# Compact 64x64 chunks and four array tiles for the levels of a triangular inverse in a hybrid DeltaNet block

## What was changed

The inverse works on 64x64 pieces. The 128 rows hold, for each of four slots of 64 columns, the two diagonal 64x64 pieces of a 128x128 matrix, one in the upper and one in the lower 64 partitions; inv, inv_rhs and inv_lhs are 128x256 where they were 128x512 (the latter two had two buffers). Each product of a level is 8 matmuls of 64x64 weights and 64 columns, placed on four tiles of the array by tile_position, where it was 4 matmuls of 128x128 and 128 columns. The transposes of a level take two slots at once: 2 matmuls where there were 4; level 1 gets its transposed operand by such transposes too. A level is one piece where it was two halves. The sixth level computes the off-diagonal 64x64 piece; ScalarE and VectorE copy it into full triangles "fin", whose diagonal pieces VectorE has written behind level five, and four 128x128 transposes with two evacuations (fin_lhs) follow in "uw". GpSimd and ScalarE prepare compact masks at the start.

```diff
-inv = sb("inv", [P, HALF])
-inv_rhs = sb("inv_rhs", [P, 2, HALF])
-inv_lhs = sb("inv_lhs", [P, 2, HALF])
+inv = sb("inv", [P, 4 * CH])
+inv_rhs = sb("inv_rhs", [P, 4 * CH])
+inv_lhs = sb("inv_lhs", [P, 4 * CH])
+fin = sb("fin", [P, 2, HALF])
+fin_lhs = sb("fin_lhs", [P, HALF])
 beta_m = sb("beta_m", [P, SEQ])
 gam = sb("gam", [P, SEQ])
...
-def own(lv):
-    return m_own[:, lv - 1, :] if lv <= LEVELS else m_ge[:, :]
-def inv_at(h, lv):
-    return ((LEVELS + 1) * h + lv) % 2
-def inv_count(h, lv, half):
-    return 2 * ((LEVELS + 1) * h + lv - 1) + half + 1
+def rhs_count(h, lv):
+    return (LEVELS + 1) * h + lv + 1
+def own_half(p):
+    return slice(CH * p, CH * (p + 1))
+def slot(s):
+    return slice(CH * s, CH * (s + 1))
+def c3(ap):
+    return ap.rearrange("p (b n) -> p b n", n=CH)
+def bm4(mask, p=slice(0, P)):
+    return mask[p].unsqueeze(1).to_broadcast([mask[p].shape[0], 4, CH])
+def y_banks(p=slice(0, P)):
+    return ps[p, 2 * BANK:4 * BANK].rearrange("p (t n) -> p t n", t=2)[:, :, 2 * CH:4 * CH]\
+        .rearrange("p t (a n) -> p t a n", n=CH)
+def fin_cross(which, p):
+    return fin[own_half(p), which, :].rearrange("p (a t n) -> p t a n", t=2, n=P)[:, :, :, own_half(1 - p)]
 def halfc(half):
     return slice(half * HALF, (half + 1) * HALF)
...
+    pool_.memset(fin[:, :, :], 0.0).then_inc(S["own_done"], 1)
+    pool_.wait_ge(S["own_set"], 1 + 4 * LEVELS)
+    pool_.tensor_tensor(m_own[:, :, :], m_pair[:, :, 0:CH], m_pair[:, :, CH:P], ALU.add).then_inc(S["own_done"], 1)
+    pool_.wait_ge(S["mask_done"], 2 + LEVELS)
+    pool_.tensor_tensor(m_new[:, :, :], m_level[:, 1:LEVELS, 0:CH], m_level[:, 1:LEVELS, CH:P], ALU.add)\
+        .then_inc(S["own_done"], 1)
...
+    for which, mask in enumerate((m_ge, m_le)):
+        for p in range(2):
+            act.activation(m_tri[own_half(p), which, :], mask[own_half(p), own_half(p)], ACT.Copy)\
+                .then_inc(S["tri_done"], 1)
...
-        act.wait_ge(S["rhs_done"], inv_count(h, 1, 1))
-        act.activation(inv[:, :], bank(7), ACT.Copy).then_inc(S["y0_evac"], 1)
+        for p in range(2):
+            act.wait_ge(S["rhs_done"], rhs_count(h, 1) - 1 + p)
+            act.activation(c3(inv[own_half(p), :]), b3(bank(7)[own_half(p)])[:, :, own_half(p)], ACT.Copy)\
+                .then_inc(S["y0_evac"], 1)
     def pools_into_cat():
         act.wait_ge(S["cnt_done"], 2 * PG + 1)
...
-                for half in range(2):
-                    if step.endswith("a"):
-                        act.wait_ge(S["s_mm"], 2 * LEVELS * h + 2 * (lv - 1) + half + 1)
-                        act.activation(t1[:, quarter(half)], bank(2 + half)[:, quarter(0)], ACT.Copy,
-                                       scale=-1.0)\
-                            .then_inc(S["t1_evac"], 1)
+                if step.endswith("a"):
+                    act.wait_ge(S["s_mm"], LEVELS * h + lv)
+                    act.activation(t1[:, 0:4 * CH].rearrange("p (t n) -> p t n", t=2),
+                                   bank(2, 2).rearrange("p (t n) -> p t n", t=2)[:, :, 0:2 * CH], ACT.Copy,
+                                   scale=-1.0).then_inc(S["t1_evac"], 1)
+                elif lv == LEVELS:
+                    act.wait_ge(S["fin_dve"], 4 * h + 2)
+                    act.wait_ge(S["y_mm"], LEVELS * (h + 1))
+                    act.activation(fin_cross(0, 1), y_banks(own_half(1)), ACT.Copy).then_inc(S["fin_act"], 1)
                 if step == GATES_AT and h + 1 == HEADS:
                     act.wait_ge(S["dense_evac"], INDEX["z", HEADS - 1, 0] + 1)
                     act.activation(z_all[:, :, :], z_all[:, :, :], ACT.Silu).then_inc(S["z_silu"], 1)
...
+                act.wait_ge(S["fin_mm"], 2 * (h + 1))
+                act.activation(fin_lhs[:, quarter(1)], bank(5)[:, quarter(0)], ACT.Copy)\
+                    .then_inc(S["fin_act"], 1)
...
         dve.tensor_tensor(b3(start[:, :]), bm(ident[:, :], TT // 2), b3(b0), ALU.subtract)\
            .then_inc(S["x0_done"], 1)
-    def inverse_operand(kind, h, lv, half, src):
-        dst = inv_rhs if kind == "rhs_done" else inv_lhs
-        dve.tensor_tensor(b3(dst[:, inv_at(h, lv), quarter(half)]), b3(src), bm(own(lv), TT // 4), ALU.mult)\
-           .then_inc(S[kind], 1)
-    def transposed_operands(h, lv):
-        for half in range(2):
-            dve.wait_ge(S["xt_mm"], 2 * LEVELS * h + 2 * (lv - 2) + half + 1)
-            inverse_operand("lhs_done", h, lv, half, bank(4)[:, quarter(half)])
+    def transposed_operand(h, lv):
+        dve.wait_ge(S["xt_mm"], LEVELS * h + lv)
+        if lv < LEVELS:
+            dve.tensor_tensor(c3(inv_lhs[:, :]), c3(bank(4)[:, 0:4 * CH]), bm4(m_own[:, lv - 1, :]), ALU.mult)\
+               .then_inc(S["lhs_done"], 1)
+        else:
+            dve.tensor_tensor(b3(inv_lhs[:, :]), b3(bank(4)[:, 0:4 * CH]),
+                              m_tri[:, :, :].rearrange("p a n -> p (a n)").unsqueeze(1).to_broadcast([P, 2, P]),
+                              ALU.mult).then_inc(S["lhs_done"], 1)
     def first_operands(h):
-        dve.wait_ge(S["own_done"], 2 * LEVELS)
-        dve.wait_ge(S["x0_done"], h + 1)
+        dve.wait_ge(S["own_done"], 3)
+        dve.wait_ge(S["tri_done"], 4)
         if h:
-            dve.wait_ge(S["y_mm"], 2 * LEVELS * h)
-        for half in range(2):
-            inverse_operand("lhs_done", h, 1, half, start[:, quarter(half)])
+            dve.wait_ge(S["y_mm"], LEVELS * h)
         dve.wait_ge(S["x0T_mm"], h + 1)
-        for half in range(2):
-            inverse_operand("rhs_done", h, 1, half, bank(7)[:, quarter(half)])
+        for p in range(2):
+            dve.tensor_tensor(c3(inv_rhs[own_half(p), :]), b3(bank(7)[own_half(p)])[:, :, own_half(p)],
+                              bm4(m_own[:, 0, :], own_half(p)), ALU.mult).then_inc(S["rhs_done"], 1)
+    def final_diagonals(h):
+        for p in range(2):
+            src = c3(inv[own_half(p), :]).unsqueeze(1).to_broadcast([CH, 2, 4, CH])
+            mask = m_tri[own_half(p), :, :].unsqueeze(2).to_broadcast([CH, 2, 4, CH])
+            dst = fin[own_half(p), :, :].rearrange("p w (s n) -> p w s n", n=P)[:, :, :, own_half(p)]
+            dve.tensor_tensor(dst, src, mask, ALU.mult).then_inc(S["fin_dve"], 1)
     def chain(h, step):
         par = h % 2
...
                    .then_inc(S["qg_done"], 1)
             elif step.startswith("level"):
                 lv = int(step[5])
-                if step.endswith("c"):
-                    for half in range(2):
-                        n = 2 * LEVELS * h + 2 * (lv - 1) + half + 1
-                        dve.wait_ge(S["y_mm"], n)
-                        if lv == 1:
-                            dve.wait_ge(S["y0_evac"], h + 1)
-                        at = inv[:, quarter(half)]
-                        dve.copy_predicated(b3(at), bm(m_level[:, lv, :].bitcast(I16), TT // 4),
-                                            b3(bank(2 + half)[:, quarter(1)]))\
-                           .then_inc(S["y_upd"], 1)
-                        dve.wait_ge(S["y_upd"], n)
-                        inverse_operand("rhs_done", h, lv + 1, half, at)
-                elif lv > 1:
-                    transposed_operands(h, lv)
+                if step.endswith("a"):
+                    transposed_operand(h, lv)
+                elif lv < LEVELS:
+                    dve.wait_ge(S["y_mm"], LEVELS * h + lv)
+                    if lv == 1:
+                        dve.wait_ge(S["y0_evac"], 2 * (h + 1))
+                    dve.copy_predicated(inv[:, :].rearrange("p (a t n) -> p t a n", t=2, n=CH),
+                                        m_new[:, lv - 1, :].bitcast(I16).unsqueeze(1).unsqueeze(1)
+                                        .to_broadcast([P, 2, 2, CH]), y_banks()).then_inc(S["y_upd"], 1)
+                    dve.wait_ge(S["y_upd"], (LEVELS - 1) * h + lv)
+                    dve.tensor_tensor(c3(inv_rhs[:, :]), c3(inv[:, :]), bm4(m_own[:, lv, :]), ALU.mult)\
+                       .then_inc(S["rhs_done"], 1)
+                    if lv == LEVELS - 1:
+                        final_diagonals(h)
+                else:
+                    dve.wait_ge(S["fin_dve"], 4 * h + 2)
+                    dve.wait_ge(S["y_mm"], LEVELS * (h + 1))
+                    dve.tensor_copy(fin_cross(1, 0), y_banks(own_half(0))).then_inc(S["fin_dve"], 1)
                 if step == "level6a" and h + 1 < HEADS:
                     x0(h + 1)
                 if h + 1 < HEADS:
                     conv_taps(dve, h + 1, TAPS.get(step, ""), taken)
             elif step == "uw":
-                transposed_operands(h, LEVELS + 1)
+                dve.wait_ge(S["fin_mm"], 2 * h + 1)
+                dve.tensor_copy(fin_lhs[:, quarter(0)], bank(4)[:, quarter(0)]).then_inc(S["fin_dve"], 1)
                 if h + 1 < HEADS:
                     first_operands(h + 1)
                     prep(h + 1, "queries")
...
     for half in range(2):
```

(113 more changed lines are left out.)

## The computation

```python
D_MODEL = 1024; SEQ = 1024; CHUNK = 64; DN_HEADS = 4; DN_HEAD_DIM = 128

def chunk_gated_delta_rule(q, k, v, g, beta):      # q, k, v, g, beta in chunks of 64 tokens
    G = jnp.cumsum(g, axis=-1)
    ...
    gamma = jnp.exp(jnp.where(incl, diff, -jnp.inf))
    kk = jnp.einsum('bhnid,bhnjd->bhnij', k, k)
    a_mat = jnp.where(strict, kk * beta[..., :, None] * gamma, 0.0) + jnp.eye(CHUNK)
    rhs = jnp.concatenate([v * beta[..., None], k * (beta * eg)[..., None]], axis=-1)
    sol = lax.linalg.triangular_solve(a_mat, rhs, left_side=True, lower=True, unit_diagonal=True)
    ...
    S, o = scan over the chunks
    return o

def reference(x, ...):
    h = rmsnorm(x, norm1_w)
    proj = h @ w_in                                # q, k, v, z, b, a and the pooling columns
    o_a = gated_deltanet(...)                      # short conv, silu, l2norm, the rule above, norm, gate
    o_b = multiscale_pool(...)                     # trailing means over 2, 4, 8, 16 tokens
    x = x + concat([o_a, o_b]) @ w_out
    h = rmsnorm(x, norm2_w)
    gate, val = split(causal_dwconv(h @ w_up) + b)
    x = x + (silu(gate) * val) @ w_down
    return rmsnorm(x, final_norm_w)
```

## Where the time went without the edit

| quantity | value |
|---|---|
| time, median of 3 runs | 446.18 us (445.42 to 446.56) |
| profiled execution: its time / span of the slowest core | 443.96 us / 441.9 us |
| spans of the 8 cores | 439.0 to 441.9 us |
| busy: TensorE (PE), its weight loads (PEld), VectorE (DVE), ScalarE (ACT), GpSimd (POOL) | 90%, 80%, 60%, 40%, 34% |
| chain that ended last, by engine | PE 62%, DVE 22%, issue 7%, ACT 5%, DMA 3% |
| 120 to 180 us: PE, DVE, ACT busy of 60 us | 55.33, 42.42, 22.54 us |
| 240 to 282 us: PE, DVE, ACT busy of 42 us | 36.23, 25.59, 11.85 us |

### Profiler output for the unedited kernel

How to read it: one execution, slowest core, us unless ns; L and a number is a source line. 1 busy time by engine, 2 the same in 40 slices (tenths; PEclk the granted TensorE clock), 3 DMA queues, 4 the chain that set the end, 5 groups by cost and what they waited for, 6 DMA issues and landing times.

```text
span 441.9 us, 6805 instructions; the slowest of 8 cores (439.0 to 441.9 us)
## 1 busy us (share of the span) xinstructions
PE 398.6 (90%) x2570; PEld 354.1 (80%) x2570; DVE 266.3 (60%) x581; ACT 178.1 (40%) x309; POOL 148.1 (34%) x154
## 2 busy tenths in 40 slices
PE   1889997999889979899889888898999999999994
PEld 1558686878678868788788787897999999999993
DVE  7997995857858677758766665542633333333333
ACT  3954482164431635214533243302543434443444
POOL 9223645703528034600121051000444444333350
PEclk9999996999999998999989999999988888888898
DMA  8822001009200031000199921410499899988201
GB/s 243 271 102 95 1 1 48 1 0 289 93 1 0 1 95 49 1 1 0 50 279 324 313 85 48 135 56 1 129 293 293 275 273 273 274 267 275 79 2 47
DMA packets 13168, 55.99 MB, mean 127 GB/s; under 512 B 1744, under 2 KB 3024, under 8 KB 10064
## 3 DMA queue, kind: packets, MB, share of 16 engines
q1 hardware_dynamic: 12848, 55.40, 40.7%
q10 hardware_dynamic: 288, 0.16, 0.2%
HBM read 55.03 MB, written 0.52 MB: 126 GB/s over the span
## 4 chain that ended last, share of the span: by engine, by line
PE 62%; DVE 22%; issue 7%; ACT 5%; DMA 3%; SPq 0%; DVEq 0%; ACTq 0%
PE ps L1668 21%; PE ps L1361 12%; PE ps L1477 3%; PE ps L1571 3%; DVE inv_lhs L1082 3%; PE ps L1306 3%; DVE kv L377 3%; PE ps L1646 2%; PE ps L1650 2%; PE ps L1648 2%; DVE inv L1164 2%; PE ps L1580 2%; DVE rstd_row L920 2%; DMA big<-in_xT 2%; DVE inv_rhs L1082 2%
## 5 line engine op out<-in xcount | busy, mean ns | idle before, releaser
L1668 PEld LDWEIGHTS ps<-kv,ring 128*128 128x128 f32 x704 | 94.5, 214 | 1.8
L1668 PE MATMUL ps<-kv,ring 128*128 128x130 f32 x704 | 94.6, 300 | 0.0
L594 POOL TENSOR_TENSOR slab_lo<-ring,slab_hi 128x1024 fp32r<-128x1024 f32 x22 | 51.9, 2359 | 111.1 <-ACT slab_hi L826 111.1
L1230 DVE SCALAR_TENSOR_TENSOR raw<-ps,cols,raw 128x128 f32<-128x128 f32 x88 | 30.9, 351 | 69.6 <-ACT raw L836 68.0
L748 ACT ACTIVATE t<-ps 128x256 f32<-128x256 f32 x48 | 18.5, 384 | 79.2 <-PE ps L1571 79.1
L1361 PE MATMUL ps<-xw_hi,slab_hi 128*128 128x512 f32 (+1 forms) x120 | 49.2, 410 | 0.0
L1361 PE MATMUL ps<-xw_lo,slab_hi 128*128 128x512 f32 (+1 forms) x120 | 47.6, 397 | 0.0
L1361 PE MATMUL ps<-xw_hi,slab_lo 128*128 128x512 f32 (+1 forms) x120 | 47.4, 395 | 0.0
L836 ACT ACTIVATE raw<-ps,cols 128x128 f32<-128x128 f32 x44 | 20.1, 457 | 50.5 <-PE ps L1668 50.5
L485 POOL TENSOR_TENSOR slab_lo<-stage,slab_hi 128x256 fp32r<-128x256 f32 x24 | 17.6, 764 | 65.9 <-ACT slab_hi L610 65.9
L1571 PE MATMUL ps<-inv_rhs,lmat 128*128 128x128 f32 x192 | 31.2, 292 | 4.3 <-DVE m_k L1184 2.8
(11 more groups left out here) (297 smaller groups left out, 785.7 us busy)
## 6 DMA issues: line engine op xcount, KB each, us to landing
ring<-in_w_up SPq DMA_DIRECT2D x22, 1024.0 KB, 8.1
ring<-in_w_down SPq DMA_DIRECT2D x22, 512.0 KB, 8.9
stage<-in_w_in SPq DMA_DIRECT2D x20, 512.0 KB, 5.1
big<-in_xT SPq DMA_DIRECT2D x8, 512.0 KB, 11.5
big<-in_w_out SPq DMA_DIRECT2D x1, 2560.0 KB, 14.1
big<-in_w_out SPq DMA_DIRECT2D x1, 1024.0 KB, 5.6
xwn<-in_xT SPq DMA_DIRECT2D x1, 520.0 KB, 5.3
big<-in_w_out SPq DMA_DIRECT2D x1, 512.0 KB, 5.9
```

What stands on the lines that cost most here:

```text
L594: pool_.tensor_tensor(down_lo[:, g % 2, :], ring_down(g), down_hi[:, g % 2, :].bitcast(F32), ALU.subtract)\
L1230: dve.scalar_tensor_tensor(y, bank(up_bank(g, e))[:, LEAD - tap:WIN - tap], cols[:, c + LEAD - tap:c + LEAD - tap + 1], y, ALU.mult, ALU.add)\
L1668: last = pe.matmul(bank(up_bank(g, e))[:, 0:WIN], ring_up(g)[:, e, k, :], h2[:, k, :], start=(k == 0), stop=(k == KT - 1))
```

## A guess before measuring

The prediction took TensorE to bound the head loop. Savings on products, transposes and waits made 26 us, less 12 us given back, net 14: 446.2 - 14 = 432 us, with 422 to 443 in 8 cases of 10.

## Measured

Faster: a run takes 3.8% less time than it did.

| quantity | before | after |
|---|---|---|
| time, median of 4 runs each | 446.37 us (445.42 to 446.92) | 429.67 us (429.13 to 433.53) |
| ratio, with its 95% interval | | 0.9621 (0.9591 to 0.9652) |
| profiled execution: its time / span of the slowest core | 443.96 / 441.9 us | 429.42 / 427.7 us |
| busy: PE, PEld, DVE, ACT | 398.6, 354.1, 266.3, 178.1 us | 380.0, 324.0, 242.0, 173.5 us |

The account below looks back on a forecast made before the run.

Parts of the forecast that it names:

- TensorE bounds the head loop, so its time counts: Head loop, 120 to 180 us: TensorE is busy 55.33 of 60 us in fixed order, so its removed time and waits count.
- The products lose 18 us of 56.6: Two products of the inverse's levels: 768 smaller matmuls running side by side leave 38 us of 56.6, so 18 us go.
- The transposes lose 4 us: TensorE's transposes in the inverse: from 24 to 16 per head, 32 fewer at about 0.13 us, 4 us.
- The waits of the second half's transposes go, 4 us: Second half's transposes in each level: their 5.0 us of waits for VectorE go with the halves, counted as 4 us.
- VectorE loses about a third of its level work, and VectorE and ScalarE are off the bound, except in the last head: Inverse levels: VectorE loses about a third, ScalarE half of 48 evacuations; both off the bound except in the last head.
- 12 us are given back, to longer waits of the state chain and for weight slabs and to the new triangle: Head loop: 12 us taken back for growing state-chain waits, possible weight-slab waits and two evacuations ahead of the keys' products.
- On the other side: small tiles run one after another, 455 us: Inverse products: 768 small-tile instructions run serially, 77 us instead of 56.6, time about 455 us; slower was given 0.09.

## Review

### Why the time fell, and where the prediction was right and wrong

The main cause has two parts, and the time falls only with both. TensorE, which is busy for nine tenths of the head loop, needs 0.48 us for a product batch of the inverse (the group of matmuls of one product, two for each level of each head) where it needed 0.89 us, 48 times (19.7 us), because 64x64 products on four tiles of the array run side by side. And the work of VectorE in the loop fell at the same time (from 145.7 to 121.1 us busy on core 7), that of ScalarE a little (from 76.1 to 69.5).

Both parts are shown by putting one back. With each product batch issued three times, so that it took TensorE 0.96 us with its entry, the kernel took 425.2 us where the kernel before took 430.2 us on the same chip: 1.1% (ratio 0.989) was left of 3.8%, and the head loop was 203.2 us, where it is 209.5 before and 192.6 after the change. So 10.6 of 16.9 us, between one half and seven tenths of the gain, hang on the cheap products; the share is not sharper, since the dose was a little more than what the change had taken off and the changed kernel was not run on that chip. With the cheap products kept and VectorE's and ScalarE's work put back to about the amount of before, nothing was left: 444.8 us against 444.3 with the level work done twice inside the steps, and 433.1 against 430.2 us with spare work put behind the level work. So the two parts do not add: the loop is a fixed order of steps that pass from TensorE to VectorE and back, and either engine alone can hold it.

Point by point:

- *TensorE bounds the head loop, so its time counts.* Right in sign, and for 58%: 11 us of additional TensorE time (each product batch issued twice) made the loop 6.4 us longer.
- *The products lose 18 us of 56.6.* The saving is right, 19.7 us by the starts, but by some luck. The 56.6 us are busy time, in which the ends of matmuls overlap with what follows; from start to next start the 48 batches took 48 x 0.89 = 43 us before and take 48 x 0.48 = 23 us after, where the estimate left 38 us. Both terms were too large by about as much.
- *The transposes lose 4 us.* Right: 32 fewer at 0.11 us, 3.5 us.
- *The waits of the second half's transposes go, 4 us.* They went (5.0 us), but level one's transposes now wait 5.8 us for ScalarE's first inverse, and TensorE's idle time in the loop rose from 19.8 to 21.4 us. With level one's sums issued ahead of its transposes this wait fell to 2.7 us, and no time was won.
- *VectorE loses about a third of its level work, and VectorE and ScalarE are off the bound, except in the last head.* The size is right (VectorE is busy for 25 us less). That it is worth nothing is the step that failed. The prediction had seen VectorE busy for 42.42 of 60 us, 71%. But convolution taps of 1.4 us each, the state update and the level work stand in one queue, and 27 us of additional work on VectorE (147.9 against 120.6 us, means of eight cores), even placed where no level waits for it, cost the whole gain and 3 us more. VectorE's row of the page of before for these taps (count | busy us, mean ns | idle before):

```profile
L377 DVE SCALAR_TENSOR_TENSOR kv<-raw,cols,kv 128x1023 f32<-128x1023 f32 (+2 forms) x18 | 24.7, 1370 | 0.3
```

- *12 us are given back, to longer waits of the state chain and for weight slabs and to the new triangle.* The sum is close, the places are not. 19.7 + 3.5 = 23.2 us came off TensorE and 5.0 us of waits went, which is 28.2 us; the loop became 16.9 us shorter, so 11.3 us were given back. Of these 6.6 us are new waits. The state chain's total did not grow (8.9 us before, 9.0 after); among the new waits are those for ScalarE's first inverse (5.8 us) and for weight slabs (3.4 us on core 7, from 0.5). The triangle does not show where the prediction put it, but at the two writes of its diagonal pieces, which stand ahead of the state update and keep TensorE waiting for 2.8 us in one head. The other 4.6 us are the granted clock: TensorE spent 17.1 us of the loop at 1.2 GHz where it spent 7.8 before, and 9.3 us at half speed lose 4.65 us of work. The prediction had no term for it.
- *On the other side: small tiles run one after another, 455 us* (its terms add up to 459). Did not happen. 16 more instructions in a running group of products on four tiles cost 0.23 us, 0.014 us each, a quarter of what half of a 128-column matmul takes (0.11 / 2 = 0.055 us). On two tiles 8 more cost 0.23 us, 0.029 us each, a half of it.

How waits and the clock hang together is seen in TensorE's timeline in the changed kernel, core 7. It waits 2.8 us for VectorE's state; a little later the dense matmuls that took 0.40 us take 0.63, until 175.5:

```profile
170.85 0.49 PE L1519 MATMUL ps<-state,kv 128*128 128x128 f32 x2 [2.81 <-DVE state L1166]
...
171.87 0.40 PE L1445 MATMUL ps<-xw_lo,slab_hi 128*128 128x512 f32 x1
...
175.13 0.63 PE L1445 MATMUL ps<-xw_hi,slab_hi 128*128 128x512 f32 x1
175.56 0.44 PE L1445 MATMUL ps<-xw_hi,slab_lo 128*128 128x512 f32 x1
175.84 0.39 PE L1445 MATMUL ps<-xw_lo,slab_hi 128*128 128x512 f32 x1
```

So a long wait can be paid more than once. The total idle time does not tell how often: it is nearly the same before and after (19.8 and 21.4 us), while the time at 1.2 GHz is 7.8 and 17.1 us. What grew with it is the number of waits over 1 us in the loop: 4 before (7.6 us together), 9 after (14.6 us), and 13 (25.8 us) with spare work put behind the level work of VectorE and ScalarE, where 35 us of the loop were at 1.2 GHz and 32.3 us idle (means of eight cores). With the products issued three times, on another chip, it was 6 (10.1 us) and 7.3 us at 1.2 GHz, so many small products do not by themselves bring the low clock. The Trainium skill (TensorE: Matmul & The Clock Gate, Part 1) describes the two levels and ties them to how busy TensorE has been; the rows above agree. No run held the clock fixed, so its 4.6 us are worked out and not shown by themselves.

Two things more are open. VectorE and ScalarE were loaded together, in the run with the level work done twice and in the one with spare work behind it; that the added waits are VectorE's is read from what TensorE waited for (16.9 us in the state chain where it was 7.7, for the latter of them, and 5.8 us for ScalarE in both the changed kernel and that run). And how much of VectorE's relief comes from fewer instructions and how much from merging the halves is not known, since no run merged the halves without making the work smaller.

### What to carry to other kernels

In a loop where TensorE is busy for nine tenths and a second engine for seven, ask of a change to one whether the other can follow: here the relief of either alone was worth 5 us at most, and both together 17. Small array tiles paid here when they came in one group on all four tiles; in short groups on two tiles they won nothing. Small new instructions ahead of a chain's update in a shared queue can become its longest wait. Before a busy share is read as slack, look for long items in that engine's queue.

### What the runs showed of the hardware

- 64x64 products of float32 with 64 columns and new weights each, taking turns on four tiles: 0.39 us for a group of 16, 0.62 for 32, 0.86 for 48, that is 0.014 to 0.015 us an instruction (the trace lists two for each product) and 0.16 us once. On two diagonal tiles 8 took 0.38 us and 16 took 0.61 us, 0.029 us each. An instruction of full 128x128 weights and 128 columns took 0.11 us.
- Going from full 128x128 matmuls to a group of tiles takes about 0.1 us more than going on with full ones (dense matmul to group 0.33 us, dense to dense 0.23 us).
- On core 7 of the changed kernel a wait of 2.8 us of TensorE was followed by some 3 us at the lower level of the clock, beginning about 1.3 us after the wait ended. Not every wait is: on core 0 of the kernel before, one of 2.5 us that ended at 222.9 us was followed by 7 us at full clock.
